# Merge-gate tiles of the input product moved among the scan stage's heads, modulation columns moved to VectorE

**Profile.** How to read it: one execution, slowest core, us unless ns; L and a number is a source line. 1 busy time by engine, 2 the same in 40 slices (tenths; PEclk the granted TensorE clock), 3 DMA queues, 4 the chain that set the end, 5 groups by cost and what they waited for, 6 DMA issues and landing times. The chain is left out here.

```text
span 4608.4 us, 59862 instructions
## 1 busy us (share of the span) xinstructions
PE 4200.9 (91%) x22088; PEld 3516.0 (76%) x22088; DVE 3230.3 (70%) x4526; ACT 2029.2 (44%) x2382; POOL 947.2 (21%) x819
## 2 busy tenths in 40 slices
PE   8987999999999789999788887898899999899997
PEld 3445777777777568888578877556699999788886
DVE  6336889888889652223288885784478894599998
ACT  1215677767677421111255564764344433233332
POOL 1010000000000100000000000100058787566664
PEclk9988999999999899999899998789899999899999
DMA  9348999999999743334311011935245445899997
GB/s 358 140 171 327 369 365 367 368 373 363 372 367 362 282 156 112 112 114 145 117 35 42 22 33 33 356 119 193 93 156 164 154 155 172 308 412 409 411 410 305
DMA packets 298811, 1073.60 MB, mean 233 GB/s; under 512 B 46212, under 2 KB 100052, under 8 KB 246708
## 3 DMA queue, kind: packets, MB, share of 16 engines
q1 hardware_dynamic: 229588, 860.06, 50.6%
q0 software_dynamic: 68832, 210.11, 11.6%
q10 hardware_dynamic: 192, 0.79, 0.1%
HBM read 917.30 MB, written 153.50 MB: 232 GB/s over the span
## 5 line engine op out<-in xcount | busy, mean ns | idle before, releaser
L1312 DVE TENSOR_TENSOR moe_low<-moe_raw,moe_high 128x2048 fp32r<-128x2048 f32 x256 | 574.7, 2287 | 55.9 <-ACT moe_high L1213 53.0
L3562 ACT ACTIVATE peer_high<-peer_raw 128x1024 fp32r<-128x1024 f32 x272 | 288.1, 1059 | 445.8 <-DMA peer_raw<-expert_v 404.2
L1213 ACT ACTIVATE moe_high<-moe_raw 128x2048 fp32r<-128x2048 f32 x256 | 477.7, 1904 | 0.9 <-PE moe_up_bank L1120 0.9
L3487 POOL DMA_INDIRECT gate_matrix<-peer_whole_gate,peer_cell x336 | 404.1, 1203 | 106.5 <-issue 105.3
L3239 DVE TENSOR_TENSOR peer_low<-peer_raw,peer_high 128x1024 fp32r<-128x1024 f32 x272 | 332.0, 1222 | 124.3 <-ACT peer_high L3562 123.5
L84 PE MATMUL peer_bank<-peer_hidden_high,peer_high 128*128 128x384 f32 x1024 | 353.6, 345 | 68.1 <-DVE peer_hidden_low L3360 67.6
L84 PE MATMUL peer_bank<-kept_t_high,peer_high 128*128 128x384 f32 (+1 forms) x1152 | 393.5, 342 | 9.1 <-DVE peer_low L3239 9.1
L85 PE MATMUL peer_bank<-kept_t_low,peer_high 128*128 128x384 f32 (+1 forms) x1152 | 392.6, 341 | 0.0
L86 PE MATMUL peer_bank<-kept_t_high,peer_low 128*128 128x384 f32 (+1 forms) x1152 | 392.6, 341 | 0.0
L86 PE MATMUL peer_bank<-peer_hidden_high,peer_low 128*128 128x384 f32 x1024 | 344.7, 337 | 0.0
L85 PE MATMUL peer_bank<-peer_hidden_low,peer_high 128*128 128x384 f32 x1024 | 344.6, 336 | 0.0
(11 more groups left out here) (601 smaller groups left out, 10254.0 us busy)
## 6 DMA issues: line engine op xcount, KB each, us to landing
moe_raw<-w_gate_up SPq DMA_DIRECT2D x256, 1024.0 KB
moe_raw<-w_down SPq DMA_DIRECT2D x128, 1024.0 KB, 7.2
peer_raw<-expert_u SPq DMA_DIRECT2D x128, 512.0 KB
peer_raw<-expert_v SPq DMA_DIRECT2D x128, 512.0 KB
zin_parts_w<-w_in SPq DMA_DIRECT2D x96, 512.0 KB, 3.8
rows<-mix_zero POOLq DMA_DIRECT2D x12, 2048.0 KB, 19.6
gate_matrix<-gla_zeros POOLq DMA_DIRECT2D x32, 768.0 KB, 40.9
hidden<-peer_gelu SPq DMA_DIRECT2D x128, 192.0 KB, 1.9
```

The source lines that it names most:

```text
L1213: act.activation(high[:, gu_slot[j]], raw[:, gu_slot[j]], ACT.Copy).then_inc(gu_high, 1)
L1312: v.tensor_tensor(low[:, slot], raw[:, slot], high[:, slot].bitcast(F32), ALU.subtract).then_inc(gu_low, 1)
L3487: pool.indirect_dma_start(out=cells, out_offset=at_cell, in_=source[:, t, h * TOPK + k:h * TOPK + k + 1], in_offset=None).then_inc(scatter ...
L3562: act.activation(high[:, k % 4], raw[:, k % 4], ACT.Copy).then_inc(cut_high, 1)
```

**Old kernel.**

- median of three runs: 4605.2 us (4602.52 to 4613.49)
- profiled execution, own time: 4610.1 us
- profiled execution, span: 4608.4 us
- TensorE busy: 4200.9 us (91%)
- VectorE busy: 3230.3 us (70%)
- ScalarE busy: 2029.2 us (44%)
- GpSimd busy: 947.2 us (21%)
- DMA: 1073.60 MB, mean 233 GB/s

**Task.**

```python
mod = silu(c) @ w_ada + b_ada            # c and c_ctx, 12 blocks of 512 columns
h = _modulate(_rmsnorm(x, norm1_w), shift, scale)
qkv, ga, ab, qb, fb2, ib, gb, mg = split(h @ w_in)     # mg: 2048 columns = 16 tiles of 128
oa, _ = _gdn_branch(qkv, ga, ab, ...)                  # delta stage, 8 heads
ob, _ = _hgrn2_branch(qb, fb2, ib, gb, ...)            # scan stage, 8 heads
g_a, g_b = split(sigmoid(mg), 2, axis=-1)
mix = (g_a * (oa @ w_pa) + g_b * (ob @ w_pb)) @ w_o    # merge stage
...                                                    # expert layer: hidden = gelu(U h), out = V (gates * hidden)
```

**Change tried.** The product's last 16 tiles (the merge gates) are made in the scan stage, two in each head, from normed tokens that the input stage now stores. The later modulation columns leave the scan stage: VectorE accumulates them in the input stage, beside the 32 `both` tiles, and TensorE sums over partitions with 64 one-column matmuls. The delta stage's gate columns are made between the steps of its first head. In the last stage hidden and gates tiles are stored and loaded in pairs (one 384 KB load each for two units, four pairs of buffers in place of four single ones), and the scatters wait for the unit count.

```diff
-BOTH, ONLY = 5 * HEADS, 6 * HEADS
+BOTH, ONLY, MERGED = 5 * HEADS, 4 * HEADS, 2 * HEADS
 # input stage, sync
-            both.loads(sp, store_both, begun=True, then=only)
+            sp.wait_ge(shifted, DC)
+            sp.dma_start(d["normed"], hT[:, :, tok]).then_inc(normed_stored, 16)
+            for k in range(BOTH - EARLY):
...
+                load_late(k)
 # input stage, vector
-            both.cut(v)
+            for k in range(BOTH - EARLY):
+                both.cut_tile(v, k // 4, k % 4)
+                modulate(k)          # four 128x512 multiply-adds
             only.cut(v)
 # input stage, tensor
+            pe.wait_ge(late_steps, 4 * (BOTH - EARLY))
+            for n in range(4 * DC):
+                b, j = divmod(n, ADA_COLS // P)
+                for q in range(2):
+                    last = pe.matmul(late_bank[:, n, q:q + 1], late_sum[q][:, b, j * P:(j + 1) * P], ones[:, 0:1], start=True, stop=True)
+            last.then_inc(late_summed, 1)
             pe.wait_ge(both.taken, BOTH - EARLY)
             only.multiply(pe)
 # delta stage: gate_rows, gate_exps, betas (scalar), log_decays, sums_of_decays, gated_decays (vector)
 # become functions called in the first head's periods, in place of a prologue
 # scan stage, gpsimd
+            for n in range(4):
+                part = slice(2 * n, 2 * n + 2)
+                pool.wait_ge(x_high, n + 1)
+                pool.tensor_tensor(low_x[:, part], raw_x[:, part], high_x[:, part].bitcast(F32), ALU.subtract).then_inc(x_low, 1)
 # scan stage, tensor
+            def multiply_merged(h, n, chunks):
+                if chunks[0] == 0:
+                    pe.wait_ge(x_low, 4)
+                    pe.wait_ge(w_low[n], h + 1)
+                    need(pe, merged_taken[1 - n], h + n)
+                for c in chunks:
+                    last = split_matmul(pe, mb[:], (high_w[:, n, c], low_w[:, n, c]), (high_x[:, c], low_x[:, c]), start=c == 0, stop=c == DC - 1)
+                if chunks[-1] == DC - 1:
+                    last.then_inc(products[n], 1)
...
                 if head(p):
+                    multiply_merged(p, 0, range(DC))
                     updates(p, 1)
-                    modulate(p, 0)
+                    if head(p + 1):
+                        multiply_merged(p, 1, range(DC // 2))
                     outputs(p)
-                    modulate(p, 1)
+                    if head(p + 1):
+                        multiply_merged(p, 1, range(DC // 2, DC))
                     sums(p)
+                    if not head(p + 1):
+                        multiply_merged(p, 1, range(DC))
 # scan stage, scalar: high_weights and take_merged, twice a head; vector: low_weights, twice a head
 # last stage
+            paced = lambda n: FIRST + n * (VBASE - FIRST - SPARE) // (HEADS * TD * TOPK)    # FIRST, SPARE = 13, 8
...
+                        if n % 4 == 0:
+                            pool.wait_ge(products, paced(n))
                         scatter(h, k, t)
...
-            def load_gated(m):
-                need(sp, gated, m - 3)
-                sp.dma_start(gates[:, m % 4], d["gate_matrix"][m]).then_inc(gates_l[m % 4], 16)
-                sp.wait_ge(hid_stored[m % STORES], 16 * (m // STORES + 1))
-                sp.dma_start(hid[:, m % 4], d["hidden"][m]).then_inc(hid_l[m % 4], 16)
+            def load_gated(pair):
+                need(sp, gated, 2 * pair - 6)
+                sp.dma_start(gates[pair % 4], gate_pairs[pair]).then_inc(gates_l[pair % 4], 16)
+                for m in (2 * pair, 2 * pair + 1):
+                    sp.wait_ge(hid_stored[m % STORES], 16 * (m // STORES + 1))
+                sp.dma_start(hid[pair % 4], d["hidden"][pair]).then_inc(hid_l[pair % 4], 16)
...
-                    for m in range(4):
-                        load_gated(m)
-                if k >= VBASE + 4:
-                    load_gated(k - VBASE)
+                    for pair in range(3):
+                        load_gated(pair)
+                if k >= VBASE + 4 and k % 2 == 0 and k + 3 < LAST:
+                    load_gated((k - VBASE) // 2 + 1)
```

More of the change, by code:

```diff
@@ L1470, in input_phase @@
         scaled, shifted, high_made, low_made = (s.sem("tokens_" + n) for n in ("scaled", "shifted", "high_made", "low_made"))
+        late_loaded = [s.sem(f"late_w_loaded{n}") for n in range(4)]
+        c_loaded, late_small, silu_made, late_steps, late_summed, late_made, late_stored = (s.sem(n) for n in (
+            "c_loaded", "late_bias_loaded", "silu_made", "late_steps", "late_summed", "late_made", "late_stored"))
+        normed_stored = s.sem("normed_stored")
         x_stored, ab_done, ab_taken, ab_stored, half_taken = (s.sem(n) for n in ("x2_stored", "ab_done", "ab_taken", "ab_stored", "half_taken"))
@@ L1513, in _ @@
             parts.loads(sp, store_parts, begun=True, then=both)
-            both.loads(sp, store_both, begun=True, then=only)
+            sp.wait_ge(shifted, DC)
+            sp.dma_start(d["normed"], hT[:, :, tok]).then_inc(normed_stored, 16)
+            for k in range(BOTH - EARLY):
+                i, n = divmod(k, 4)
+                if i:
+                    sp.wait_ge(both.products, k - 3)
+                    sp.dma_start(both.slots[:, n], d["w_in_2"][EARLY + k]).then_inc(both.loaded[n], 16)
+                    store_both(i - 1, n)
+                load_late(k)
+            for n in range(4):
+                only.load_first(sp, n)
+                store_both((BOTH - EARLY) // 4 - 1, n)
             only.loads(sp, store_only, begun=True)
+            sp.wait_ge(late_made, 1)
+            sp.dma_start(d["mod"][:, 2 * DC:], late[:]).then_inc(late_stored, 16)
             sp.wait_ge(ab_taken, 1)
@@ L1585, in _, with modulate @@
             parts.cut(v, begun=1)
-            both.cut(v)
+            v.wait_ge(x_stored, 16)
+            v.wait_ge(silu_made, 1)
+            def modulate(k):
+                b = k // 4
+                v.wait_ge(late_loaded[k % 4], 16 * (b + 1))
+                for n in range(2):
+                    c = 2 * (k % 4) + n
+                    for q in range(2):
+                        total = late_sum[q][:, b]
+                        if c:
+                            v.wait_ge(late_steps, 4 * k + 2 * n + q - 1)
+                            ins = v.scalar_tensor_tensor(total, late_w[:, k % 4, n], silu_c[:, c, q:q + 1], total, ALU.mult, ALU.add)
+                        else:
+                            ins = v.tensor_scalar(total, late_w[:, k % 4, n], silu_c[:, c, q:q + 1], None, ALU.mult)
+                        ins.then_inc(late_steps, 1)
+            for k in range(BOTH - EARLY):
+                both.cut_tile(v, k // 4, k % 4)
+                modulate(k)
             only.cut(v)
+            v.wait_ge(late_small, 16)
+            v.wait_ge(late_summed, 1)
+            v.tensor_tensor(late[:], late_bank, b_ada[:].unsqueeze(2).to_broadcast([P, 4 * DC, 2]), ALU.add).then_inc(late_made, 1)
         @block.tensor
@@ L1878, in _, with gate_rows, gate_exps, betas @@
             act.activation(alog[:], alog[:], ACT.Exp).then_inc(pre_a, 1)
-            act.activation(cols[:, BETA], ab[:, :, 2 * HEADS:], ACT.Sigmoid).then_inc(pre_a, 1)
             act.wait_ge(pre_v, 2)
             act.activation(sp2[:], sp2[:], ACT.Exp).then_inc(pre_a, 1)
-            act.wait_ge(pre_a, 3)
+            act.wait_ge(pre_a, 2)
             act.activation(sp2[:], sp2[:], ACT.Ln, bias=1.0).then_inc(pre_a, 1)
[L1884 to L1889, removed]
-            act.wait_ge(made, 24)
+            act.wait_ge(made, 24)
+            def gate_rows():
+                act.wait_ge(pre_t, 2)
+                act.activation(rows[0:2 * HEADS], pre_banks[0:2 * HEADS, 0:NB], ACT.Copy).then_inc(pre_a, 1)
+            def gate_exps():
+                act.wait_ge(pre_v, 10)
+                act.activation(cols[:, EK], cols[:, EK], ACT.Exp).then_inc(pre_a, 1)
+                act.activation(cols[:, BE], cols[:, GC], ACT.Exp).then_inc(pre_a, 1)
+                act.activation(cols[:, TOT], cols[:, TOT], ACT.Exp).then_inc(pre_a, 1)
+            def betas():
+                act.activation(cols[:, BETA], ab[:, :, 2 * HEADS:], ACT.Sigmoid).then_inc(pre_a, 1)
             def silu(h, n):
@@ L1990, in _ @@
                         root_q(n)
+                        if n == 0:
+                            betas()
                     if l == 5 and ahead:
@@ new lines, in sums_of_decays @@
+            def sums_of_decays():
+                ve.wait_ge(pre_t, 1)
+                for r in dirs:
+                    part = slice(r * HEADS, (r + 1) * HEADS)
+                    s_.mark(ve.tensor_copy(cols[:, GC, :, part], t_bank[:, r, 0:NB * HEADS].rearrange("p (b h) -> p b h", h=HEADS)))
+                ve.wait_ge(pre_v, s_.now())
+                s_.mark(ve.tensor_copy(cols[:, TOT], t_bank[:, 2, 0:NB * 2 * HEADS].rearrange("p (b h) -> p b h", h=2 * HEADS)))
+                ve.wait_ge(pre_v, s_.now())
```

(121 more changed lines are left out.)

97 lines of the change are left out of this document (62 added, 35 removed).

**Forecast.** The prediction took TensorE to set the input stage's end, and VectorE and full DMA engines to limit the last stage's V half. Its terms, -87 + 23 + 18 - 8 - 8 = -62 us, gave 4543 us, range 4510 to 4575 us.

**After the run.** Faster: a run takes 1.1% less time than it did.

The changed kernel takes 4554.5 us (median of four runs, 4545.7 to 4556.1); the kernel before took 4603.9 us (4597.8 to 4613.5) in the runs beside it. The ratio is 0.9886 with a 95% interval of 0.9874 to 0.9897: 49 us less. The forecast was 4543 us with a range of 4510 to 4575.

What follows compares the result with a forecast made beforehand.

Steps and rivals of the forecast that it cites:

- Sixteen tiles at 5.44 us, 87 us: Input stage: TensorE sets the end at one token-only tile per 5.44 us, so sixteen fewer take 87 us off.
- 64 one-column sums at 0.36 us each, 23 us: Input stage: 64 one-column matmuls between two products, with nothing hiding them, priced like the ab product's matmuls, add 23 us.
- VectorE's four extra multiply-adds fit beside a tile with context: Input stage, tiles with context: VectorE's four extra multiply-adds per tile fit beside the tile; no time added in the sum.
- The scan stage grows by 2.3 us a head, 18 us: Scan stage: TensorE gets 3.7 us more a head, partly filling waits; 2.3 us a head taken, 18 us in all.
- strongest case for a slower kernel: Scan stage as one dependent cycle through VectorE, TensorE and ScalarE: heads lengthen 10.9 us, 87 us in all; about 4622 us.
- The delta stage's first head begins 8 us earlier: Delta stage: its first head begins earlier, an estimated 8 us saved.
- 8 us in the last stage, from VectorE's waits, since the bytes stay: Last stage, V half: DMA engines full at 409 GB/s, so pairing saves only VectorE's waits for hidden tiles; 8 us.

**Why the prediction was right, and which terms of it were mis-sized.**

The main cause of the 49 us is that sixteen tiles were taken from a stage where TensorE alone sets the time (it is busy in all of it) and put into one where they lengthen no steady head. In the input stage the token-only tiles fell from 255.6 to 168.6 us, 87.0 us. With only the tiles put back there, and everything else of the change kept, the kernel took 4626.8 us, 72 us more than with them moved and 20 us more than before any change. Against that kernel the tiles added 13.4 us to the scan stage, 266.1 to 279.5 us. The rest of the change, taken together, therefore cost 20 us by the medians. The traces show 17 to 18 us of it: moving the modulation columns added 27.3 us of sums and 9.4 us of a late first load and took 5.4 us off the scan stage, while the delta and last stages gave back 5.8 and 8.9 us and the merge stage took 1.0 us more. Whether the tiles would have been hidden beside the modulation products too was not tried.

Point by point:

- *Sixteen tiles at 5.44 us, 87 us.* Right: 87.0 us.
- *64 one-column sums at 0.36 us each, 23 us.* Right in kind, a little small: the gap grew by 27.3 us, and with nearly all sums left out 25.2 us of it went. Each took 0.43 us, at a granted clock of 0.50. The 0.36 us came from the product of 32 columns just ahead of them (the ab product). It ran mostly at 0.50 too, at the same 0.43 us, but its first matmuls still ran at 2.4 GHz, and so its mean was lower.
- *VectorE's four extra multiply-adds fit beside a tile with context.* This step failed, by 9.4 us. The work did fit, but its first operand came late: VectorE waited 22.2 us for the first modulation weights, whose load the queue issued only behind the last stores of the tiles before. The next weight cut stands behind that wait, and TensorE stood still for 6.8 us and ran at a mean clock of 0.89 in the first 30 us. With those loads issued earlier it was busy throughout at 1.00, the stretch took 258.7 us again and the kernel 4545.1 us, 9.4 us less than the changed kernel.
- *The scan stage grows by 2.3 us a head, 18 us.* Direction right, size and place wrong: it grew by 8.0 us, and 6.9 us of that come before the first head's output is stored (84.7 to 91.6 us). The next six heads took 170.9 us before and 171.5 us after. One mis-sized term is the modulation product that left. It was priced at 7.2 us a head from its second half, 3.6 us in each head; its first half ran in part at the lower clock and took 4.5 to 6.2 us, 5.4 us on average. TensorE's timeline before the change (start us, us) shows the shortest of them, and the longest with the second updates ahead of it:

```profile
2910.19 4.54 PE L2790 MATMUL gla_scores<-gla_w_ada,gla_silu_c 128*2 128x512 f32 x8
```

```profile
2990.39 5.29 PE L2763 MATMUL gla_kv<-gla_v,gla_kdt 64*128 64x128 f32 x22 [2.23 <-DVE gla_state L2883]
2995.61 6.19 PE L2790 MATMUL gla_scores<-gla_w_ada,gla_silu_c 128*2 128x512 f32 x8
```

So a head lost 5.4 + 3.6 = 9.0 us of TensorE and gained 10.9 us, 1.9 us more in place of 3.7. Over the six heads TensorE was busy 4.9 us more, 159.4 against 154.5 us, and the mean clock rose from 0.86 to 0.96. The place was missed as well. Up to the first head's store the stage took 75.8 us without tiles and modulation products, 84.7 us with the products and 91.6 us with the tiles. TensorE waited 2.8 us there for the weight cut of the first tile, which then took 8.0 us, more than half of it at the lower clock. The forecast's strongest case for a slower kernel, each head longer by both its tiles, did not occur: without any such work in the stage a head took 28.9 us on average, no less than with it (28.6 us). The time given for that case was also added up wrongly: 4605 + 87 - 87 + 23 is 4628 us, and not 4622.
- The Trainium skill ("TensorE: Matmul & The Clock Gate", section "What's actually happening") says the default state of TensorE is the throttled one, and activity releases it. The scan stage agrees: without tiles it ran at a granted clock of 0.57 to 0.76, with them at 0.88 to 1.00. The profile's busy share alone does not decide it, though, as the sums kept TensorE busy all the time at a clock of 0.50. At the lower clock the other work of six heads kept TensorE busy for 136.9 us, where it took 92 us beside the tiles. This is a likely reason why taking all extra work out of the stage made its steady heads no shorter, but no run separates it from the chain through the other engines.
- *The delta stage's first head begins 8 us earlier.* Right in kind: the stage took 5.8 us less, and its first output was stored 194.8 us after its first load in place of 200.3 us. No run has this part alone.
- *8 us in the last stage, from VectorE's waits, since the bytes stay.* The sum was right (8.9 us), but partly by luck, as the reason was mostly wrong. The step that failed is that with the same bytes only VectorE's waits could be saved. These fell by 13.5 us, but the rate of the DMA engines also rose, from 409 to 416 GB/s. With each pair loaded as two halves, all else equal, the waits stayed low (21.6 us, against 19.5 us in the changed kernel and 33.0 us before), yet the rate fell back to 409 to 411 GB/s, the last stage grew by 6.8 us and the kernel took 4559.3 us. So some 7 of the 9 us came with the larger transfers. Full DMA engines were not at a fixed rate: pairs in transfers of 384 KB with rows of 3 KB moved a little faster than in transfers of 192 KB with rows of 1.5 KB. The pacing of the scatters has no run of its own.

The closeness of the total is in part luck, as the errors cancelled: +9.4 us not foreseen, +4 us on the sums, +2 us on the delta stage and +1 us on the merge stage, against 10 us too many in the scan stage and 1 us too few gained in the last. By the traces the change brought 55.5 us where 62 were forecast; the rest of the distance to the medians' 49 us is the traced execution of before, which was above its median.

**What to carry to other kernels.**

Work on a bound engine is worth its full time where it leaves a stage that this engine alone limits, and may cost next to nothing in a pipelined stage that several engines limit; read both prices, at the clock each stretch really had. When an engine gets background work, look at when its first operand is issued and what stands behind the first wait: a mean that fits says nothing of the first piece. Here a matmul of one column cost the same 0.43 us as one of 32 columns at the lower clock, with the weight load busy all the time, so price such a block by its weight loads at the clock it really has. Putting it where the engine waits anyway is worth a try; no run here did.

**What the runs showed of the hardware.**

- Four GpSimd subtractions of 1024 columns with two operands took 11.1 us, 2.8 us each, and each of the four VectorE products that ran in that time took about 2.2 us longer: 2.83 to 2.85 us in place of 0.68 us for 512 columns, 3.1 in place of 0.95 us for 768. With the subtractions on VectorE, where they took 4.6 us together, its products had their usual length. The Trainium skill ("SBUF — State Buffer", section "SBUF: two separate sides") calls the pair of ports that these two engines share an exclusive lock, which a VectorE operation with two SBUF inputs takes against a GpSimd operation that reads SBUF; the trace agrees, as four products and four subtractions filled the same 11 us, one beside each, though it does not show the lock itself.
- TensorE dropped to 1.2 GHz during fp32 matmuls with 32 columns and stayed there through 64 matmuls of one column (clock 0.50 from 1996 to 2026 us), though the profile has it busy for all of that time. Just before, in split matmuls of 256 and 512 columns, the clock was 1.00 (1977 to 1987 us), and it was 1.00 again 5 us behind the last sum.
- The clock of a scan head is not the same in each execution. In the traces of five kernels whose scan heads have the same work, heads at 1.00 took 28.2 to 29.0 us and others at 0.88 to 0.90 took 31.1 to 31.6 us: two of these in the changed kernel's trace, three, two and one in three others and none in the full heads of the fifth. Each such head makes the stage some 3 us longer.
